# Last attention of a two-block layer stack: rotary logits as two products of split operands over stacked halves

## The diff under test

The rotary product of a unit becomes two products of fp32r operands, with one stationary operand. `qst` (a new buffer, per pair parity and head) holds for head j the rounded rotary query on the head's own 64 rows and the rest on the other 64. `kst` holds in slice 0 the rounded key on both halves, and in slice 1 + j the rest of the key on head j's rows with zero elsewhere. So the first product gives hi x hi + lo x hi and the second hi x lo.

The queries' rotation leaves TensorE. VectorE multiplies 32 rows at a time by the sine and writes the result to the neighbouring 32 rows (`turn0` to `turn3`); the signs move into the frequencies, and `k.rot` changes its signs for the keys. Then come the cosine product (`cos`), the sum (`add`) and for each head a rounding copy and a subtraction (`split0`, `split1`). Two tables place these pieces at units; a number of 8 means the first unit of the next pair. The rotary queries before splitting have one buffer in place of two, `rotate` and its waits in `sum_squares` go, and logits wait at block 0 of each head for that head's split.

```diff
-    ROT_UNIT = {True: 6, False: 4}
+    ROPE_EVEN = {5: ("turn0", "turn1"), 6: ("turn2", "turn3", "cos"), 7: ("add", "split0"), 8: ("split1",)}
+    ROPE_ODD = {3: ("turn0", "turn1"), 4: ("turn2", "turn3"), 5: ("cos",), 6: ("add", "split0"), 7: ("split1",)}
...
-            if j == 0:
-                pe.wait_ge(*self.on("rope_made", 3 * r + 2))
+            pe.wait_ge(*self.on("rope_lo", 2 * r + j))
...
-        pe.matmul(bank[:, 0:n], k.qpe[:, r % 2, b * P:n], k.kpe[:, j, 0:n], start=False, stop=False)
+        rotary = k.qst[:, r % 2, j, b * P:n]
+        pe.matmul(bank[:, 0:n], rotary, k.kst[:, 0, 0:n], start=False, stop=False)
+        pe.matmul(bank[:, 0:n], rotary, k.kst[:, 1 + j, 0:n], start=False, stop=False)
...
+    def rope(self, dve, r, piece):
+        k, own = self.k, self.k.qpe[:]
+        if piece[:4] == "turn":
+            q = int(piece[4])
+            if q == 0:
+                dve.wait_ge(*self.on("norm_out", self.normed[(r, "PE")]))
+            made, taken = slice(32 * q, 32 * q + 32), slice(32 * (q ^ 1), 32 * (q ^ 1) + 32)
+            dve.tensor_tensor(k.rope[made, :], k.qpe[taken, :], k.sin[taken, :], ALU.mult
+                              ).then_inc(k.sem["rope_turned"], 1)
+        elif piece == "cos":
+            dve.wait_ge(*self.on("rope_turned", 4 * r + 3))
+            dve.tensor_tensor(own, own, k.cos[:], ALU.mult).then_inc(k.sem["rope_made"], 1)
+        elif piece == "add":
+            dve.wait_ge(*self.on("rope_made", 2 * r))
+            dve.tensor_tensor(own, own, k.rope[:], ALU.add).then_inc(k.sem["rope_made"], 1)
+        else:
+            j = int(piece[5])
+            head, rest = slice(64 * j, 64 * j + 64), slice(64 - 64 * j, P - 64 * j)
+            dve.wait_ge(*self.on("rope_made", 2 * r + 1))
+            dve.tensor_copy(k.qst[head, r % 2, j, :], k.qpe[head, :]).then_inc(k.sem["rope_hi"], 1)
+            dve.wait_ge(*self.on("rope_hi", 2 * r + j))
+            dve.tensor_tensor(k.qst[rest, r % 2, j, :], k.qpe[head, :], k.qst[head, r % 2, j, :].bitcast(F32),
+                              ALU.subtract).then_inc(k.sem["rope_lo"], 1)
...
-        self.rope(dve, 0)
+        for piece in ("turn0", "turn1", "turn2", "turn3", "cos", "add", "split0"):
+            self.rope(dve, 0, piece)
         self.norm_out(dve, 0, "Q1")
+        self.rope(dve, 0, "split1")
...
-                if at == self.ROT_UNIT[r % 2 == 0]:
-                    self.rope(dve, r)
+            for made, unit in ((r, at), (r - 1, at + 8)):
+                if 0 < made < self.PAIRS:
+                    for piece in (self.ROPE_ODD if made % 2 else self.ROPE_EVEN).get(unit, ()):
+                        self.rope(dve, made, piece)
```

More of the change, by code:

```diff
@@ L147 @@
  hg_diff hg_decay hg_x hg_a hg_a_out hg_kv hg_state hg_o hg_const
- gate prod_a prod_b merged v_out rope_made
+ gate prod_a prod_b merged v_out rope_turned rope_made rope_hi rope_lo
  strip_step strip_mm strip_out
@@ L263, in __init__ @@
         )
+        self.qst = sb("qst", [P, 2, 2, T], F32R)
         self.ps = ctx.enter_context(nc.psum_tensor("ps", [P, 8, T], F32))
@@ L2534, in plan @@
                           evacuated=range(7), norm_sq=range(7), norm_sum=range(3), norm_log=range(3), norm_rstd=range(3),
-                          scaled=range(6), x_hi=range(6), x_lo=range(6), norm_out=range(7), rope_rot=[0],
+                          scaled=range(6), x_hi=range(6), x_lo=range(6), norm_out=range(9), rope_rot=[0],
                           rope_step=range(19))
@@ L2719, in vector @@
         k, V = self.k, self.k.V
-        dve.memset(k.kpe[64:P, 0, :], 0.0).then_inc(k.sem["norm_out"], 1)
-        dve.memset(k.kpe[0:64, 1, :], 0.0).then_inc(k.sem["norm_out"], 1)
+        for j in range(2):
+            rest = slice(64 - 64 * j, P - 64 * j)
+            none = k.half_ones[rest, 64 * j:64 * j + 64].unsqueeze(1).to_broadcast([64, T // 64, 64])
+            dve.tensor_copy(k.kst[rest, 1 + j, :].rearrange("p (a c) -> p a c", c=64), none
+                            ).then_inc(k.sem["norm_out"], 1)
         for n in range(KD + 2):
@@ L2768, in rotary_keys @@
         dve.wait_ge(*self.on("norm_out", 4))
+        dve.tensor_tensor(plain, plain, k.sq[1][:], ALU.add).then_inc(k.sem["norm_out"], 1)
+        dve.wait_ge(*self.on("norm_out", 5))
+        dve.tensor_copy(k.kst[:, 0, :], plain).then_inc(k.sem["norm_out"], 1)
+        dve.wait_ge(*self.on("norm_out", 6))
         for j in range(2):
             own = slice(64 * j, 64 * j + 64)
-            dve.tensor_tensor(k.kpe[own, j, :], plain[own, :], k.sq[1][own, :], ALU.add).then_inc(k.sem["norm_out"], 1)
+            dve.tensor_tensor(k.kst[own, 1 + j, :], plain[own, :], k.kst[own, 0, :].bitcast(F32), ALU.subtract
+                              ).then_inc(k.sem["norm_out"], 1)
     def query_low(self, dve, m):
@@ L3280, in plan @@
         self.e = k.events(1, product=[key for key in order if key not in self.ends], norm_sq=five, norm_sum=five, norm_log=five, norm_rstd=five,
-                          norm_out=five, v_out=range(len(values)), rope_rot=range(self.PAIRS),
-                          rope_made=range(3 * self.PAIRS), logits=u, row_min=u, probs_raw=u, row_recip=u, probs=u,
+                          norm_out=five, v_out=range(len(values)),
+                          rope_turned=range(4 * self.PAIRS), rope_made=range(2 * self.PAIRS), rope_hi=range(2 * self.PAIRS), rope_lo=range(2 * self.PAIRS), logits=u, row_min=u, probs_raw=u, row_recip=u, probs=u,
                           probs_t=u, probs_t_out=u, pv=u, y_hi=range(16), y_lo=range(16))
@@ L3382, in sum_squares @@
             pe.wait_ge(*self.on("norm_log", n - 1))
[L3383 to L3386, removed]
         pe.matmul(k.ps[:, 7, :], k.half_ones if name == "PE" else k.ones, k.tmp[n % 2][:], start=True, stop=True
                   ).then_inc(k.sem["norm_sum"], 1)
[L3390 to L3394, removed]
     def logits(self, pe, u):
@@ L3455, in tensor @@
         self.project(pe, 1, "Q0")
-        self.rotate(pe, 0, "PE")
         self.sum_squares(pe, 0, "Q1")
@@ L3470, in tensor @@
                 self.values(pe, u - 3)
-            if r < self.PAIRS and at == self.ROT_UNIT[r % 2 == 0]:
-                self.rotate(pe, r, "Q1" if r % 2 == 0 else "PE")
     def square(self, act, r, name):
@@ L3870, in _constants @@
     for m in range(P):
[L3871 to L3874, removed]
+        c[m + half if m % 64 < half else m - half, 3 * P + m] = -1.0
     c[:, 4 * P] = EPS
@@ L3877, in _constants @@
     freq = np.exp(np.float32(-math.log(10000.0)) * np.arange(half, dtype=np.float32) * np.float32(2.0 / 64))
-    c[:, 4 * P + 2] = np.tile(freq.astype(np.float32), 4)
+    c[:, 4 * P + 2] = np.concatenate([freq, -freq, freq, -freq]).astype(np.float32)
     starts = np.array(bucket_starts(), np.float32)
@@ L3997 @@
     arrays["vecs"] = np.concatenate(cols, axis=1)
-    nc = bacc.Bacc("TRN2", target_bir_lowering=False, num_devices=1)
+    nc = bacc.Bacc("TRN2", target_bir_lowering=False, num_devices=1, dynamic_dma_scratch_size=8192)
     dram = {n: nc.dram_tensor("in_" + n, v.shape, mybir.dt.from_np(v.dtype), kind="ExternalInput").ap()
```

6 lines of the change are left out of this document (3 added, 3 removed).

## What the kernel has to compute

```python
def rotary(x, pos):                      # halves x1, x2 of 32 columns each
    return concatenate([x1 * cos - x2 * sin, x1 * sin + x2 * cos])
...
q_nope = rms_norm_2(q[..., :128], q_nope_norm)            # 16 heads
q_pe = rotary(rms_norm_2(q[..., 128:], q_pe_norm), pos)   # 64 columns a head
...
sc = (einsum('bqhd,bkhd->bhqk', qn, k_nope)
      + einsum('bqhr,bkr->bhqk', qp, k_pe)) * scale       # one k_pe for all heads
a = softmax(where(causal, sc, NEG_INF))
out = einsum('bhqk,bkhv->bqhv', a, v)
```

## Baseline

| | us |
|---|---|
| three runs | 3014.73, 3010.95, 3014.52 |
| median of the runs | 3014.52 |
| profiled execution | 3012.53 |
| its span in the profile | 3010.7 |
| the units of the last attention, in it | about 2210 to 2475 |

### One profiled run, no edit

One profiled execution on the slowest core, in us unless ns is written; L12 is line 12 of the kernel. 1 busy time (PEld: TensorE's weight loads), 2 busy tenths in 40 slices (PEclk: granted clock), 3 DMA queues, 4 the chain that ended last, 5 costly groups with the idle time before them and its releaser, 6 DMA issues.

```text
span 3010.7 us, 36545 instructions
## 1 busy us (share of the span) xinstructions
PE 2897.0 (96%) x12794; PEld 2213.7 (74%) x12802; DVE 1802.4 (60%) x2790; ACT 904.5 (30%) x1606; POOL 294.6 (10%) x213
## 2 busy tenths in 40 slices
PE   8999989998999999998999999999889999999999
PEld 6777857776676888875767688887667768788887
DVE  6775356885445555356466777746755544777646
ACT  2111023343433111033354333202355540333202
POOL 1111003342140111000000011100000000011100
PEclk9999999999999999999999999999999999999999
DMA  4335322121122222322221222332211102222332
GB/s 150 110 110 122 100 80 79 64 71 53 46 83 71 92 96 94 96 81 82 86 78 58 77 98 91 99 96 77 88 42 36 36 28 92 83 91 98 98 95 94
DMA packets 78549, 249.86 MB, mean 83 GB/s; under 512 B 8840, under 2 KB 15368, under 8 KB 78440
## 3 DMA queue, kind: packets, MB, share of 16 engines
q1 hardware_dynamic: 65232, 229.74, 23.3%
q10 hardware_dynamic: 13208, 18.71, 2.4%
HBM read 238.32 MB, written 9.96 MB: 82 GB/s over the span
## 4 chain that ended last, share of the span: by engine, by line
PE 88%; DVE 7%; ACT 3%; issue 2%; DMA 0%; ACTq 0%; POOL 0%; SPq 0%; DVEq 0%; POOLq 0%
PE ps L317 25%; PE ps L318 24%; PE ps L319 24%; PE ps L3387 1%; PE ps L3432 1%; PE ps L3408 1%; PE ps L3409 1%; PE ps L907 1%; PE ps L2904 1%; DVE w_lo L300 1%; PE ps L2180 1%; DVE w_hi L291 1%; PE ps L2889 1%; PE ps L1547 1%; PE ps L2159 1%
## 5 line engine op out<-in xcount | busy, mean ns | idle before, releaser
L317 PE MATMUL ps<-xh,w_hi 128*128 128x512 f32 x2152 | 883.2, 410 | 33.3 <-DVE xl L487 13.5
L318 PE MATMUL ps<-xl,w_hi 128*128 128x512 f32 x2152 | 855.6, 398 | 0.0
L319 PE MATMUL ps<-xh,w_lo 128*128 128x512 f32 x2152 | 854.8, 397 | 0.0
L291 DVE CAST w_hi<-raw 128x1024 fp32r<-128x1024 f32 (+1 forms) x438 | 302.4, 690 | 743.9 <-PE ps L319 706.8
L317 PEld LDWEIGHTS ps<-xh,w_hi 128*128 128x128 f32 x2152 | 406.9, 189 | 172.9 <-issue 56.9
L300 DVE TENSOR_TENSOR w_lo<-raw,w_hi 128x1024 fp32r<-128x1024 f32 (+1 forms) x386 | 502.4, 1302 | 28.5
L318 PEld LDWEIGHTS ps<-xl,w_hi 128*128 128x128 f32 x2152 | 407.5, 189 | 99.8 <-issue 8.9
L319 PEld LDWEIGHTS ps<-xh,w_lo 128*128 128x128 f32 x2152 | 406.7, 189 | 99.5
L317 PE MATMUL ps<-ah,w_hi 128*128 128x512 f32 x704 | 278.3, 395 | 0.0
L319 PE MATMUL ps<-ah,w_lo 128*128 128x512 f32 x704 | 278.3, 395 | 0.0
L318 PE MATMUL ps<-al,w_hi 128*128 128x512 f32 x704 | 278.2, 395 | 0.0
(11 more groups left out here) (429 smaller groups left out, 3707.6 us busy)
## 6 DMA issues: line engine op xcount, KB each, us to landing
raw<-in_ffn_up SPq DMA_DIRECT2D x90, 512.0 KB, 3.3
raw<-in_conv_up SPq DMA_DIRECT2D x88, 512.0 KB, 3.2
raw<-in_ffn_down SPq DMA_DIRECT2D x32, 512.0 KB, 3.5
raw<-in_conv_down SPq DMA_DIRECT2D x32, 512.0 KB, 3.5
raw<-in_merge SPq DMA_DIRECT2D x24, 512.0 KB, 3.2
raw<-in_ple_gate SPq DMA_DIRECT2D x24, 512.0 KB, 3.2
raw<-in_diff SPq DMA_DIRECT2D x24, 512.0 KB, 3.3
raw<-in_mla SPq DMA_DIRECT2D x20, 512.0 KB, 3.2
```

The costliest lines, as they stand in the source:

```text
L291: dve.tensor_copy(self.w_hi[s][:, 0:n], self.raw[r][:, 0:n]).then_inc(self.sem["slot_hi"], 1)
L317: pe.matmul(out, wh, xh, start=start, stop=False)
L318: pe.matmul(out, wh, xl, start=False, stop=False)
L319: return pe.matmul(out, wl, xh, start=False, stop=stop)
```

## Forecast, written ahead of the run

TensorE, busy for 96% of the span, was taken to set the pace. Terms 12.2 + 3.1 + 3.5 - 1.3 + 6.8 = 24.3 us on the profiled 3012.53 gave 3036.8, say 3037; range 3018 to 3046.

## Measured

Slower: a run takes 0.99% more time than it did.

The changed kernel took 3044.16 us, the median of six runs (3039.50 to 3049.01), beside 3014.62 for six runs of the kernel before on the same chip: a ratio of 1.0099, 95% interval 1.0085 to 1.0113. It is slower by about 1%, where 3037 was forecast with a range of 3018 to 3046. The profiled execution took 3046.73, span 3044.9. The median is 29.5 us longer, where 24.3 was forecast. Over the six runs time and clock go together: 3039.50 at a mean granted clock of 0.982, 3049.01 at 0.979.

A forecast was written before the change was run, and what follows sets the result against it.

The forecast's parts named there:

- Even seam: After an even pair's units: logits wait 6.7 us for VectorE's split, pair 38.80 to 42.85, +4.05 us, three times.
- The pieces that fit (2995): Rival at VectorE's eighth unit beside an even pair: it ends 6.7 us sooner, TensorE's saving counts, 2995 us; 12%.
- Odd seam: After an odd pair, split in the seventh of eight units: next logits start later, +0.77 us, four times.
- Start: First pair: turns, cosine, sum and split follow the weight rounding, so the first logits come 3.5 us later.
- The split product: TensorE's rotary product as two passes: 0.47, 0.36, 0.24, 0.22 us by width, saving about 0.88 a head.
- VectorE's turns: Rotation on VectorE: four turns on 32 rows, each taken at 0.72 us as for halves, 2.88 in all.
- The clock: Behind the three even-seam stalls and the start, the granted clock falls, losing 1.7 us each, 6.8 in all.
- Last pair: No projections beside it: two heads save 1.76 us, the last split takes some of it, -1.3 us.
- `Latents`, put at nothing: Shared keys: some 1.2 us more VectorE time, hidden as the key norm waits for ScalarE; uncovered, 1.2 once.
- the forecast by itself: Whole kernel: the main forecast without its rivals, 3032 to 3044 us, given 58%.

The follow-up runs named there:

- new places: The changed kernel with its pieces at other units, mostly ahead of the norms, and at the start ahead of the weight rounding: 3006.31 us, ratio 0.9973.
- the stalls filled: The changed kernel plus products nobody reads in front of TensorE's wait at each even seam and at the start, nothing moved: 3039.23 us, ratio 1.0077.
- the start mended: The kernel with new places, plus four unread products at the start and the weight rounding moved to the second unit: 3002.38 us, ratio 0.9955.
- the pieces ahead: The changed kernel, same units, with a unit's pieces ahead of its norms and weight rounding, except units holding the first turn: 3019.09 us, ratio 1.002.
- the rotation alone: The changed kernel without the splits: VectorE rotates in pieces, the product stays plain fp32, `Latents` as before: 3040.57 us, ratio 1.0091.

## Afterwards

### Why the prediction was right

The sign, the mechanism and the place were as forecast: VectorE's last pieces of the rotation behind the key's norm, at the end of the eighth unit. By its terms, in the profiled execution:

- **Even seam, +4.05 each.** From the row maximum to the key's norm 10.18 was worked out and 10.09 measured, then 2.66 and 2.78; the stall 6.7 and 6.85; the pair 42.85 and 43.0. Right. The pieces that fit (2995) would have needed the eighth unit to end 6.7 us sooner, and the kernel with new places shows that a change of order can do that, which this change did not have.
- **Odd seam, +0.77 each.** Without the clock an odd pair would take 33.84; with the stalls filled it takes 33.98. Right.
- **Start, +3.5.** From the end of the weight rounding to the first logits it was 2.07 and is 5.64: 3.57. Right.
- **The split product.** The chain after answers to the earlier trace rows; one row for each of two passes, at 128, 256, 384 and 512 columns:

```profile
2250.63 0.06 PE ps L3409
2250.69 0.11 PE ps L3410
...
2254.94 0.12 PE ps L3409
2255.06 0.12 PE ps L3410
...
2259.85 0.17 PE ps L3409
2260.02 0.18 PE ps L3410
...
2265.00 0.23 PE ps L3409
2265.23 0.23 PE ps L3410
```

  0.24, 0.35 and 0.46 were put at 0.24, 0.36 and 0.47. The narrow one was taken at its old price, 0.22, and takes 0.17 by this chain. The Trainium skill, "TensorE: Matmul & The Clock Gate", section "Back-to-back issue gap", gives 0.081 for a narrow pass, and by that the two are 0.16: here the row agrees. It gives 0.131 for 512 columns as well, and there the row, 0.23 for these operands, decides.
- **VectorE's turns.** 0.72 apart was carried over from halves to quarters. Four of them last 2.83 at the start and 2.82 with new places, three steps of 0.71 and one duration: right. The Trainium skill, "VectorE: DVE Perf Modes", section "Two Vector instructions with no wait between them", holds such an instruction until those before it have finished; the rows agree.
- **The clock, 4 x 1.7.** The three falls behind even seams have the right price (4.9 for 5.1). For the fourth, at the start, the number fits: the first pair takes 31.66 for 29.20 before, 2.46 more, where 0.77 and 1.7 stood in the sum; but no run shows by itself how much of that is the clock, and the estimate above is 1.3. And two falls came that the sum did not have, behind the odd seams at 2407.05 and 2488.41: the pair behind the first lasts 2.4 longer than its like. What a fall costs goes with how long TensorE works at the lower level behind the first logits: by windows of 0.5 us that is 3.2, 3.3 and 4.3 us at the three even seams (1.44, 1.50 and 1.94 came back when they were filled) and 5.4 at 2407.05.
- **Last pair, -1.3.** Wrong, and the clock has a part in it. From its first logits to its last value product it is 33.9 before and 34.1 after; with new places it is 33.9, and 33.8 with the start mended. In the change, with new places and with the start mended the clock is low for some us behind the first logits, in the last two without any wait for a split; with the pieces ahead it stays up, as it does before, and there the pair takes 33.3. The first 8 us of the pair, with new places and with the pieces ahead:

```profile
2446.70:2454.70 8.00, 6.80 (x42) 6.00 (x41) 5.04 (x15) 2.96 (x10) 0.00 (x0) 0.79 0.00 0
...
2461.10:2469.10 8.00, 5.92 (x44) 5.01 (x43) 5.62 (x16) 3.64 (x12) 0.00 (x0) 1.00 0.00 0
```

  So 0.6 of the 1.76 that the products save can show; in that kernel TensorE's waits for ScalarE's turned probabilities in the pair come to 4.6 us, for 3.7 before, and that is most of the rest.
- **`Latents`, put at nothing.** VectorE's added work for the shared keys was hidden, as forecast: it still idles for 3.46 ahead of the key's norm, 4.39 before. But from its first instruction of `Latents` to the rotary norm of pair 0 it is 85.27 before and 85.10 in the rotation alone, which keeps the old `Latents`, and 87.38 in the change and 86.96 to 87.44 in the other five: **+2.1** in the change, and 1.7 to 2.2 in the others that have the new one. Most of it is a low clock that lasts longer behind two pauses of the old length (last section).

The forecast stood at 3036.8 for the profiled execution and this took 3046.73. Of the 9.9 us between, 3.1 lie ahead of everything that changed: VectorE's first instruction of `Latents` starts at 2119.79 before and at 2122.88 after, and in the executions of the experiments at 2118.15 to 2123.03, so this is the scatter of single executions. Some 2.1 lie in `Latents`, 3.1 from there to the last pair, most of that at the seam at 2407, and 1.6 in the last pair and what follows. The step that was mis-sized is the clock, counted at the long stalls only: `Latents` and the last pair, put at 0 and -1.3, are off by it as well, and all of these misses lie on one side. That the median still lies inside the range, 2 us below its upper end and at the edge of the 3032 to 3044 of the forecast by itself, is in part the range's width.

### What to carry to other kernels

That an engine is half idle does not say that work put there is free: look at what stands ahead in its own order when the waiting engine asks, and try the last piece of the new work ahead of the instructions that wait for a third engine. The same instructions made this kernel 1% slower in one order and 0.3% faster in another. Price a stall with what the clock takes behind it, and where the stall can't go, work that nobody reads can hold the clock, as it did at the three long stalls here.

### What was not expected of the hardware

- **A fall of the clock behind a short stall, and not always.** All four odd seams stand for 1.87 us, after 1.33 to 1.38 for ScalarE's probabilities and two products between. Behind 2250.17 and 2328.59 the clock was 1.00, behind 2407.05 and 2488.41 it was 0.50. With the long stalls filled it fell behind three of the four, those at 2326.94 and 2405.26 (0.55) and 2483.58 (0.58). In the last pair it fell behind a single wait of 1.20 for ScalarE's probabilities with new places, and of 1.14 with the start mended; before, it stayed up behind one of 1.16. What decides it stays open.
- **A low clock that lasts longer behind the same pause.** At the start of `Latents` TensorE stands for 7.54 us in both kernels. Before, it works from 2123.25 and the clock is back at 1.00 by 2127; after, it works from 2126.47, and the windows are:

```profile
2130.10:2132.10 2.00, 2.00 (x6) 1.58 (x5) 2.00 (x4) 2.00 (x4) 0.00 (x0) 0.50 0.00 0
2132.10:2134.10 2.00, 2.00 (x9) 1.59 (x8) 0.20 (x1) 0.19 (x1) 0.00 (x0) 0.89 0.00 0
```

  By these rows it works at 1.2 GHz until about 2132.5, for 6.1 us, where before it was 3.4: 2.6 us more at half the clock, some 1.3 us lost. Behind the pause ahead of the units, which is 4.64 for 4.63, it is the same: before, the clock was back by 2195.0, 3.8 us behind the pause, and after it is low for the 5.4 us from the pause's end on:

```profile
2195.60:2201.00 5.40, 5.37 (x11) 3.28 (x11) 0.82 (x2) 2.39 (x4) 0.00 (x0) 0.52 0.00 0
```

  This is no matter of one execution, nor of where the pause falls. In the five experiments that have the change's `Latents` the work at the lower level behind the first pause lasts 5.4 to 6.1 us (the pause ends at 2121.75 to 2126.63), and in the rotation alone, with the `Latents` of before, 3.0 (the pause ends at 2125.90). What brings it about, in `Latents` or in the larger buffer and the smaller space for descriptors that these six kernels share, stays open.
